# GpSimd's differences of the feed-forward input in a room of their own, begun ahead of the second half's transposes

## The chip, the cores and the metric

The kernel runs on one core of one Trainium2 chip. Its engines work side by side and meet at semaphores: TensorE (PE in the profile), VectorE (DVE), ScalarE (ACT), GpSimd (POOL) and SyncE (SP), whose queue issues the DMAs. The metric is the device time in microseconds of one execution.

## The reference, cut to what matters

One decoder layer on a sequence of 1024 rows and 1024 columns, in float32: RMS norm, stick-breaking attention with 16 heads and a cross-attention with 4, the output projection added to the residual, and then the part where the change lies:

```
x = x + jnp.concatenate([mix, cross], axis=-1) @ w_out[i]
x = x + swiglu(rms_norm(x, ffn_norm[i]), w_gate[i], w_up[i], w_down[i])
```

with `swiglu(h, g, u, d) = (silu(h @ g) * (h @ u)) @ d` and a feed-forward width of 2816, that is 11 chunks of two blocks of 128 hidden columns.

## The kernel before, in words

**Precision.** Each float32 matmul is made of three passes on operands cut into a high and a low part (high x high, high x low, low x high). ScalarE makes the high part by a Copy into another number format, VectorE or GpSimd the low part by a subtraction.

**The feed-forward input.** The normed x is transposed so that the hidden dimension lies on the partitions. It comes in two halves of 512 sequence rows: `f_h[0]`, `f_l[0]` (high and low of the first half) and `f_h[1]`, `f_l[1]` (second half), each with 8 slices `k` of 128 x 512. The first half's transposes stand between the matmuls of the output projection (`pe_project`, L1060), the second half's eight (`pe_turn`, L783) between those of the first gate and up products (`pe_first`, L1139). A transpose of either half reads rows that VectorE has scaled: `dve_scale` takes a reciprocal (L755) and a `tensor_scalar` of 128 x 1024 (L757) for each 128 rows. The second half's four scales stand on VectorE behind `dve_first_w` 0 to 3 (L1125, low parts of the first weights), and ahead of `dve_first_w` 4 to 7. PE waits for all four before the second half's first transpose.

**The sums.** From the second chunk on, gate and up products take 7 products instead of 8 (a Strassen-like scheme in Winograd's form), and for it four sums of the input are made once. With F11, F21 the slices k = 0 to 3 and 4 to 7 of the first half and F12, F22 those of the second half, in the program's names:

- `f11` = high + low of F11: `pool_f11` on GpSimd (L1196), four instructions
- `ft_x[1]` = F12 - F11 and `ft_x[3]` = F22 - F12 in `dve_second` (L1182, L1185), right behind each transpose of the second half
- `ft_x[2]` = `ft_x[3]` + `f11`: `dve_second_sums` (L1191), four instructions
- `f4` = F21 - F11 - `ft_x[3]`: `pool_f21` on GpSimd makes F21 (L1203) and takes `f11` away (L1207), four instructions each; `dve_f4` on VectorE (L1213) takes `ft_x[3]` away

For each of the four, ScalarE makes the high part (`act_f_high`, L1223) and VectorE the low part (`dve_f_low`, L1230), in the order 2, 1, 3, 4.

**What the next chunk waits for.** The weights of the second chunk come by four DMAs into `part_x[0]`. Two of them land in the room of `f11`, so SP may issue them only when `f11` is read for the last time: `sp_part` waits for `s_ts` >= 4 (the four sums, L1270) and for `s_tp` >= 12 (all twelve GpSimd instructions, L1271). The other two are behind them in SP's queue. `pool_sums` (L1286, L1289, L1290) then makes the weights' sums, VectorE the first low part (`dve_part_low`, L1322), and PE's first product of the loop follows (`pe_product`, L1354), behind `pe_first` of the second half. GpSimd's queue is: `pool_f11`, `pool_f21`, `pool_b_low` 0 (L1517, waits for ScalarE's `act_b_high` 0, L1513), `pool_sums`, `pool_last_sum` (L1300), three `pool_a_sum`. ScalarE's has `act_b_high` 0 and `act_a_high` 0 right behind `act_f_high` 2.

**Rooms.** `f4` lies in the room of `xn[2]` and `xn[3]`, the scaled rows that the second half's transposes read, so `pool_f21` waits for the last of those transposes. The order of the work on each engine is written out by hand; there is no planner.

Of the kernel before, what the change touches and what calls it, by code (L numbers as in the profile page):

```python
# [5 lines left out]
ALU = mybir.AluOpType  # L6
ACT = mybir.ActivationFunctionType
AX = mybir.AxisListType
F32 = mybir.dt.float32
# [3 lines left out]
P = 128  # L13
BANK = 512
# [4 lines left out]

def trunk(nc, x, mem, norms, w_mem_kv, w_out, w_gate, w_up, w_down, sb_w_in, out):  # L20
    _, S, D = x.shape
    NT = S // P
    KC = D // P
# [32 lines left out]
    with ExitStack() as ctx:  # L56
        cursor = [-(-nc.sbuf_base // 32) * 32]
        
        def at(name, shape, dt, off):
            return nc.alloc_sbuf_tensor_at(name, shape, dt, offset=off)  # L60
# [12 lines left out]
        def sem(name):  # L73
            return ctx.enter_context(nc.semaphore(name))
# [23 lines left out]
        o_at = cursor[0]  # L98
# [79 lines left out]
        f_h = [at("f_h0", [P, KC, BANK], F32R, qk_at), at("f_h1", [P, KC, BANK], F32R, h_at)]  # L178
        f_l = [at("f_l0", [P, KC, BANK], F32R, qk_at + 4 * ROW), at("f_l1", [P, KC, BANK], F32R, h_at + 16 * KB)]
# [17 lines left out]
                  3: (v0_at - 2 * ROW, v0_at), 4: (h_at + 32 * KB, h_at + 40 * KB)}  # L197
        f11 = at("f11", [P, 4, BANK], F32, low_at + 4 * KB)
        f12 = at("f12", [P, 4, BANK], F32, sum_at[1][0])
        f4 = at("f4", [P, 4, BANK], F32, raw_at)  # L200
        ft_x = {i: at(f"ft_x{i}", [P, 4, BANK], F32, a) for i, (_, a) in sum_at.items() if i < 4}
        ft_h = {i: at(f"ft_h{i}", [P, 4, BANK], F32R, a) for i, (a, _) in sum_at.items()}
        ft_l = {i: at(f"ft_l{i}", [P, 4, BANK], F32R, a) for i, (_, a) in sum_at.items()}

# [37 lines left out]
        s_xt = sem("x_transposed")  # L242
        s_xh = sem("x_high_done")
        s_xl = sem("x_low_done")
# [402 lines left out]
        s_op = sem("projection_ready")  # L647
# [24 lines left out]
        s_ts = sem("f_sums_by_vector")  # L672
        s_tp = sem("f_sums_by_gpsimd")
# [9 lines left out]
        flat = "p c n -> p (c n)"  # L683

        XU0 = 4 + 2 * KC + 1
# [384 lines left out]
        PROJECTED = 3 * NT + 1  # L1070
# [84 lines left out]
        def dve_first(dve, half, fb):  # L1155
            n = 2 * half + fb
            dve.wait_ge(s_sg, n + 1)
            dve.wait_ge(s_gp, 2 * n + 2)
            dve.tensor_tensor(a_x(0, BLOCKS.index((fb, half))), ps[:, 5 + 2 * fb], sig[:, :], ALU.mult
                              ).then_inc(s_bl, 1)  # L1160
# [13 lines left out]
        def dve_second(dve, c):  # L1174

            k, src, gain = c % 4, turn_ps(XU0 + KC + c), gains[:, 2, c:c + 1]
            dve.wait_ge(s_xh, XU0 + KC + c + 1)
            dve.scalar_tensor_tensor(f_l[1][:, c], src, gain, f_h[1][:, c].bitcast(F32), ALU.mult, ALU.subtract)
            if c < 4:
                if c == 0:  # L1180
                    dve.wait_ge(s_tp, 4)
                dve.scalar_tensor_tensor(ft_x[1][:, k], src, gain, f11[:, k], ALU.mult, ALU.subtract  # L1182
                                         ).then_inc(s_xl, 1)
            else:
                dve.scalar_tensor_tensor(ft_x[3][:, k], src, gain, f12[:, k], ALU.mult, ALU.subtract  # L1185
                                         ).then_inc(s_xl, 1)

        def dve_second_sums(dve):
            dve.wait_ge(s_xl, XU0 + 2 * KC)
            for k in range(4):  # L1190
                dve.tensor_tensor(ft_x[2][:, k], ft_x[3][:, k], f11[:, k], ALU.add).then_inc(s_ts, 1)  # L1191
# [6 lines left out]

        def pool_f21(pool):

            pool.wait_ge(s_xt, XU0 + 2 * KC)
            for k in range(4):
                pool.tensor_tensor(f4[:, k], f_h[0][:, 4 + k].bitcast(F32), f_l[0][:, 4 + k].bitcast(F32), ALU.add  # L1203
                                   ).then_inc(s_tp, 1)
            for k in range(4):
                pool.wait_ge(s_tp, 5 + k)
                pool.tensor_tensor(f4[:, k], f4[:, k], f11[:, k], ALU.subtract).then_inc(s_tp, 1)  # L1207

        def dve_f4(dve):
            dve.wait_ge(s_tp, 12)  # L1210
            dve.wait_ge(s_xl, XU0 + 2 * KC)
            f = f4[:, :, :].rearrange(flat)
            dve.tensor_tensor(f, f, ft_x[3][:, :, :].rearrange(flat), ALU.subtract).then_inc(s_ts, 1)  # L1213

        F_ORDER = (2, 1, 3, 4)

        def act_f_high(act, i):
            if i == 4:
                act.wait_ge(s_gp, G0)
                act.wait_ge(s_ts, 5)  # L1220
            else:
                act.wait_ge(s_ts, 4)
            act.activation(ft_h[i][:, :, :].rearrange(flat), (f4 if i == 4 else ft_x[i])[:, :, :].rearrange(flat),  # L1223
                           ACT.Copy).then_inc(s_uh, 1)

        def dve_f_low(dve, i):
            dve.wait_ge(s_uh, F_ORDER.index(i) + 1)
            if i == 3:
                dve.wait_ge(s_ts, 5)
            dve.tensor_tensor(ft_l[i][:, :, :].rearrange(flat), (f4 if i == 4 else ft_x[i])[:, :, :].rearrange(flat),  # L1230
                              ft_h[i][:, :, :].rearrange(flat).bitcast(F32), ALU.subtract).then_inc(s_ul, 1)
# [408 lines left out]
        def act_body(act, c, par, first=False, ahead=True):  # L1640
# [7 lines left out]
            if first:  # L1648
                act_f_high(act, 4)
# [151 lines left out]
        def _(pool):  # L1801
# [34 lines left out]
            for t in range(NT):  # L1836
                pool_part(pool, t)
            pool_f11(pool)
            pool_f21(pool)
            pool_b_low(pool, 0, 0, 0)  # L1840
            pool_sums(pool, 1, 0)
# [17 lines left out]
        def _(act):  # L1859
# [96 lines left out]
            for c in range(4, KC):  # L1956
                act_second(act, c)
            act_f_high(act, 2)
            act_b_high(act, 0, 0, 0)
            act_a_high(act, 0, 0, 0)  # L1960
            act_first(act, 0, 1)
            act_f_high(act, 1)
            act_f_high(act, 3)
            act_first(act, 1, 0)
# [19 lines left out]
        def _(dve):  # L1984
# [6 lines left out]
            for c in range(2 * KC):  # L1991
# [5 lines left out]
                if c in ROOT_AT:  # L1997
                    k = ROOT_AT[c]
# [94 lines left out]
            for c in range(5, KC):  # L2093
                dve_second(dve, c)
            dve_second_sums(dve)
            dve_f_low(dve, 2)
            dve_first(dve, 0, 1)
            dve_a_low(dve, 0, 0, 0)
            dve_f_low(dve, 1)
            dve_f4(dve)  # L2100
            dve_first(dve, 1, 0)
            dve_f_low(dve, 3)
            dve_part_low(dve, 1, 0, 0)
# [117 lines left out]
```

## Time and profile before

| | us |
|---|---|
| median of 3 runs | 1351.88 (1351.41 to 1352.13) |
| span of the profiled execution, first to last instruction | 1348.8 |
| PE busy | 1323.4 (98% of the span) |
| DVE, ACT, POOL busy | 1039.0, 685.7, 421.0 |
| PE idle before the loop's first product | 2.36 |

For the profiled execution only its span is given, and no whole time of its own; the median of the runs lies 3.1 above the span. A row of a timeline gives start and length in us; idle time before it and who ended it stand in brackets. Rows of one line that follow each other are merged, and the length then covers them all. Ends overlap the next start by some 0.07 us on VectorE and, by the modelled pipeline, by some 0.16 us on TensorE: the time an instruction takes from its queue is read from start to start.

### The profile page before, as it was taken

What the parts mean: (1) busy time and instruction counts of PE and PEld (TensorE: products, weight loads), DVE (VectorE), ACT (ScalarE), POOL (GpSimd) and SP (SyncE); (2) the same over time, 40 slices, a digit from 0 to 9 for tenths busy, and PEclk for the clock granted to TensorE, in tenths of its full rate; (3) what the DMA queues carried; (4) which work ended last, traced back from release to release, by engine and by line L of the source; (5) the groups of instructions that cost most, each with busy time, mean ns of one, the idle gap of its engine ahead of it and who ended that gap; (6) DMA issues with size and microseconds to landing.
All of it is one profiled execution on the core that took longest, in us unless ns stands there. A gap on an engine that the chain in (4) does not pass through costs nothing.

```text
span 1348.8 us, 20586 instructions
## 1 busy us (share of the span) xinstructions
PE 1323.4 (98%) x6854; PEld 1089.2 (81%) x6854; DVE 1039.0 (77%) x1222; ACT 685.7 (51%) x1202; POOL 421.0 (31%) x309
## 2 busy tenths in 40 slices
PE   7999999999999999899999999999999999999999
PEld 4877888888888888678888788888888888888887
DVE  6677889897988988985347877878777687877866
ACT  6676666666676666773245334333333334333341
POOL 1000000000000000313014955648465474654731
PEclk9999999999999999999999999999999999999999
DMA  7100101101000101103301221211212112121103
GB/s 249 32 24 17 35 22 33 30 16 31 23 25 27 34 17 47 47 17 117 102 17 44 74 68 50 64 55 39 70 39 71 61 39 70 31 72 56 52 32 125
DMA packets 90469, 69.92 MB, mean 52 GB/s; under 512 B 4144, under 2 KB 75824, under 8 KB 90416
## 3 DMA queue, kind: packets, MB, share of 16 engines
q1 hardware_dynamic: 90416, 69.24, 16.6%
q8 instruction: 31, 0.51, 0.2%
q14 instruction: 22, 0.18, 0.0%
HBM read 65.03 MB, written 4.19 MB: 51 GB/s over the span
## 4 chain that ended last, share of the span: by engine, by line
PE 90%; DVE 3%; POOL 3%; ACT 2%; issue 1%; DMA 1%; SPq 0%; DVEq 0%; POOLq 0%; ACTq 0%
PE ps L1354 27%; PE ps L337 17%; PE ps L1529 14%; PE ps L1060 8%; PE ps L391 5%; PE ps L375 5%; PE ps L365 4%; PE ps L306 3%; PE ps L1584 2%; PE ps L1139 1%; PE ps L843 1%; PE ps L783 1%; POOL f L1207 1%; PE ps L986 1%; PE ps L950 1%
## 5 line engine op out<-in xcount | busy, mean ns | idle before, releaser
L1539 DVE TENSOR_TENSOR x<-ps,x 128x2048 f32<-128x2048 f32 x70 | 160.2, 2289 | 93.3 <-PE ps L1529 93.3
L584 POOL TENSOR_TENSOR o_t<-o_t,pv_low 128x256 f32 x24 | 22.7, 946 | 469.9 <-ACT o_t L477 469.9
L1322 DVE TENSOR_TENSOR part_l<-part_x,part_h 128x512 fp32r<-128x512 f32 x140 | 141.6, 1036 | 26.5 <-POOL part_x L1300 17.9
L1517 POOL TENSOR_TENSOR bl<-bx_B,bh 128x512 fp32r<-128x512 f32 x70 | 91.9, 1313 | 195.0 <-ACT bh L1513 195.0
L337 PE MATMUL ps<-hh,w_h 128*128 128x512 f32 x336 | 140.5, 418 | 0.0
L465 ACT ACTIVATE a_h<-ps 128x256 fp32r<-128x256 f32 (+2 forms) x96 | 78.0, 812 | 121.7 <-PE ps L375 121.1
L337 PE MATMUL ps<-hh,w_l 128*128 128x512 f32 x336 | 132.0, 393 | 0.0
L337 PE MATMUL ps<-hl,w_h 128*128 128x512 f32 x336 | 131.3, 391 | 0.0
L1354 PE MATMUL ps<-ft_h,part_l 128*128 128x512 f32 x320 | 124.5, 389 | 0.0
L1354 PE MATMUL ps<-ft_h,part_h 128*128 128x512 f32 x320 | 124.5, 389 | 0.0
L1354 PE MATMUL ps<-ft_l,part_h 128*128 128x512 f32 x320 | 124.5, 389 | 0.0
L577 DVE TENSOR_TENSOR a_l<-ps,a_h 128x256 fp32r<-128x256 f32 (+2 forms) x96 | 91.5, 953 | 39.8 <-ACT a_h L465 39.6
L1365 ACT ACTIVATE kept<-ps 128x512 f32<-128x512 f32 x60 | 35.7, 595 | 160.9 <-PE ps L1354 160.9
L1529 PE MATMUL ps<-bh,ah 128*128 128x512 f32 x280 | 109.0, 389 | 0.5 <-DVE x L1539 0.5
L1529 PE MATMUL ps<-bl,ah 128*128 128x512 f32 x280 | 108.9, 389 | 0.0
L551 DVE TENSOR_TENSOR_SCAN fail<-fail,own 128x129 f32<-128x129 f32 (+3 forms) x128 | 105.2, 849 | 0.0
L1513 ACT ACTIVATE bh<-bx_B 128x512 fp32r<-128x512 f32 x70 | 44.2, 631 | 101.8 <-PE ps L1529 98.0
L1354 PE MATMUL ps<-f_h,part_h 128*128 128x512 f32 x240 | 93.5, 390 | 2.4 <-DVE part_l L1322 2.4
L1315 ACT ACTIVATE part_h<-part_x 128x512 fp32r<-128x512 f32 x140 | 83.0, 621 | 22.4 <-POOL part_x L1289 14.6
L1354 PE MATMUL ps<-f_l,part_h 128*128 128x512 f32 x240 | 93.4, 389 | 0.0
L1354 PE MATMUL ps<-f_h,part_l 128*128 128x512 f32 x240 | 93.4, 389 | 0.0
L564 DVE TENSOR_TENSOR succ<-fail,succ 128x256 f32<-128x256 f32 (+2 forms) x96 | 92.1, 960 | 0.3
(280 smaller groups left out, 3414.9 us busy)
## 6 DMA issues: line engine op xcount, KB each, us to landing
w_raw<-in_sb_w_in SPq DMA_DIRECT2D x52, 256.0 KB, 2.8
bx_B<-in_w_down SPq DMA_DIRECT2D x44, 256.0 KB, 3.1
part_x<-in_w_gate SPq DMA_DIRECT2D x40, 256.0 KB, 2.9
part_x<-in_w_up SPq DMA_DIRECT2D x40, 256.0 KB, 2.9
wo_raw<-in_w_out SPq DMA_DIRECT2D x20, 256.0 KB, 2.8
x_in<-in_x SPq DMA_DIRECT2D x8, 512.0 KB, 7.9
x<-in_x SPq DMA_DIRECT2D x16, 256.0 KB, 5.9
out<-x SPq DMA_DIRECT2D x16, 256.0 KB, 2.0
```

What stands on the lines that cost most here:

```text
L337: mm = pe.matmul(j_ps[:, 0], w[:, kc // 4, kc % 4], h[:, kc, half * BANK:(half + 1) * BANK], start=(kc == 0 and i == 0), stop=(kc == KC - ...
L465: act.activation(a_h[:, :, 0:w // P, col * P:(col + 1) * P], t_ps[:, :, 0:w].rearrange("p h (j q) -> p h j q", q=P), ACT.Copy).then_inc(s_ ...
L551: dve.tensor_tensor_scan(back, back, own[:, BANK - w:BANK + 1][:, ::-1], 0.0, ALU.mult, ALU.max).then_inc(s_scan, 1)
L564: done = dve.tensor_tensor(g, f[:, :, 1:w + 1], g, ALU.mult)
L577: dve.tensor_tensor(a_l[:, :, 0:w // P, c], t_ps[:, :, 0:w].rearrange("p h (j q) -> p h j q", q=P), a_h[:, :, 0:w // P, c].bitcast(F32), A ...
L1060: mm = pe.matmul(out_bank(i), o[k][t // 4][:, t % 4 * P:t % 4 * P + P], w[k][:, :], start=(at_ == 0 and j == 0), stop=(at_ == len(order) - ...
L1315: act.activation(part_h[p][:, :, :].rearrange(flat), part_x[m][p][:, :, :].rearrange(flat), ACT.Copy).then_inc(s_fh, 1)
L1322: dve.tensor_tensor(part_l[m][p][:, :, :].rearrange(flat), part_x[m][p][:, :, :].rearrange(flat), part_h[p][:, :, :].rearrange(flat).bitca ...
L1354: mm = pe.matmul(product_bank(m, p), w[:, k], g[:, k], start=(p in (0, 1, 3) and k == 0 and i == 0), stop=(k == 3 and i == 2), skip_group_ ...
L1517: pool.tensor_tensor(bl[(par + k) % 2][:, :], bx[B_OPS[k]][:, :], bh[(par + k) % 2][:, :].bitcast(F32), ALU.subtract).then_inc(s_bw, 1)
L1529: mm = pe.matmul(ps[:, t], g[:, t * P:(t + 1) * P], w[:, :], start=(k in (0, 4, 5) and i == 0), stop=(i == 2), skip_group_check=True)
L1539: dve.tensor_tensor(o, ps[:, 0:4], o, ALU.add).then_inc(s_x2, 1)
```

## The change: what it does

`pool_f21` writes to a new tensor `f21` at `o_at`, the room of `o_l[0]`, `o_l[1]` (low parts that the output projection reads) and later of `ft_h[2]`. It waits for the first half's last low part and for the end of the projection (`s_op` >= `PROJECTED`) instead of the second half's last transpose. `dve_f4` reads `f21` and writes `f4`, and stands right behind `dve_second_sums` on VectorE instead of behind `dve_f_low` 1. Since `f21` lies where `ft_h[2]` is written, `act_f_high` 2 now waits for `dve_f4` too. No instruction is added or taken away.

```diff
+        f21 = at("f21", [P, 4, BANK], F32, o_at)
...
         def pool_f21(pool):
-            pool.wait_ge(s_xt, XU0 + 2 * KC)
+            pool.wait_ge(s_xl, XU0 + KC)
+            pool.wait_ge(s_op, PROJECTED)
             for k in range(4):
-                pool.tensor_tensor(f4[:, k], f_h[0][:, 4 + k].bitcast(F32), f_l[0][:, 4 + k].bitcast(F32), ALU.add
+                pool.tensor_tensor(f21[:, k], f_h[0][:, 4 + k].bitcast(F32), f_l[0][:, 4 + k].bitcast(F32), ALU.add
                                    ).then_inc(s_tp, 1)
             for k in range(4):
                 pool.wait_ge(s_tp, 5 + k)
-                pool.tensor_tensor(f4[:, k], f4[:, k], f11[:, k], ALU.subtract).then_inc(s_tp, 1)
+                pool.tensor_tensor(f21[:, k], f21[:, k], f11[:, k], ALU.subtract).then_inc(s_tp, 1)
 
         def dve_f4(dve):
             dve.wait_ge(s_tp, 12)
             dve.wait_ge(s_xl, XU0 + 2 * KC)
-            f = f4[:, :, :].rearrange(flat)
-            dve.tensor_tensor(f, f, ft_x[3][:, :, :].rearrange(flat), ALU.subtract).then_inc(s_ts, 1)
+            dve.tensor_tensor(f4[:, :, :].rearrange(flat), f21[:, :, :].rearrange(flat),
+                              ft_x[3][:, :, :].rearrange(flat), ALU.subtract).then_inc(s_ts, 1)
...
         def act_f_high(act, i):
             if i == 4:
                 act.wait_ge(s_gp, G0)
-                act.wait_ge(s_ts, 5)
-            else:
-                act.wait_ge(s_ts, 4)
+            act.wait_ge(s_ts, 4 if i in (1, 3) else 5)
...
             dve_second_sums(dve)
+            dve_f4(dve)
             dve_f_low(dve, 2)
             dve_first(dve, 0, 1)
             dve_a_low(dve, 0, 0, 0)
             dve_f_low(dve, 1)
-            dve_f4(dve)
             dve_first(dve, 1, 0)
```

## Rows read from the trace of the kernel before

**Rows 1.** The page: busy time of each engine.

```profile
PE 1323.4 (98%) x6854; PEld 1089.2 (81%) x6854; DVE 1039.0 (77%) x1222; ACT 685.7 (51%) x1202; POOL 421.0 (31%) x309
```

**Rows 2.** Waits of PE: engine line waited for: us in total, times, longest.

```profile
PE ps L1354 <- DVE part_l L1322: 2.4, 1, 2.4
PE ps L1529 <- DVE x L1539: 0.5, 1, 0.5
```

**Rows 3.** The chain that ended last, around that wait: start us, us, what.

```profile
724.15 5.92 POOL f L1203 x4
730.08 7.97 POOL f L1207 x4
...
738.12 0.37 SPq L1277
...
738.59 3.46 DMA part_x<-in_w_gate
...
742.18 3.08 POOL part_x L1286
...
745.40 3.16 POOL part_x L1289
```

**Rows 4.** Timeline of PE: projection's end, first transpose, the wait's two sides.

```profile
701.57 0.39 PE L1060 MATMUL ps<-wo_h,o_l 128*128 128x512 f32 x1
701.79 0.39 PE L1139 MATMUL ps<-f_h,gw_h 128*128 128x512 f32 x1
...
708.60 0.60 PE L783 MATMUL ps<-ident,xn 128*128 128x128 f32 x4
...
748.88 0.39 PE L1139 MATMUL ps<-f_h,gw_l 128*128 128x512 f32 x1
751.62 0.50 PE L1354 MATMUL ps<-f_h,part_h 128*128 128x512 f32 x1 [2.36 <-DVE part_l L1322]
```

**Rows 5.** Timeline of DVE, behind the projection's end.

```profile
702.60 1.28 DVE L1125 TENSOR_TENSOR gw_l<-f_raw,gw_h 128x512 fp32r<-128x512 f32 x2
...
704.00 0.75 DVE L757 TENSOR_SCALAR xn<-x,rstd 128x1024 f32<-128x1024 f32 x1
704.66 0.16 DVE L755 RECIPROCAL rstd<-rms 128x1 f32<-128x1 f32 x1
...
706.58 0.75 DVE L757 TENSOR_SCALAR xn<-x,rstd 128x1024 f32<-128x1024 f32 x1
```

**Rows 6.** Timelines of POOL and DVE, both busy on SBUF.

```profile
728.34 1.74 POOL L1203 TENSOR_TENSOR f<-f_h,f_l 128x512 f32<-128x512 f32 x1
728.85 1.77 DVE L1191 TENSOR_TENSOR ft_x<-ft_x,f 128x512 f32<-128x512 f32 x1
730.04 1.73 POOL L1207 TENSOR_TENSOR f<-f,f 128x512 f32<-128x512 f32 x1
730.55 1.77 DVE L1191 TENSOR_TENSOR ft_x<-ft_x,f 128x512 f32<-128x512 f32 x1
```

**Rows 7.** The same engines: POOL alone, DVE's four sums, DVE with PSUM beside POOL.

```profile
690.43 5.04 POOL L1196 TENSOR_TENSOR f<-f_h,f_l 128x512 f32<-128x512 f32 x4 [44.08 <-DVE f_l L794]
726.27 6.05 DVE L1191 TENSOR_TENSOR ft_x<-ft_x,f 128x512 f32<-128x512 f32 x4
724.83 0.75 DVE L1178 SCALAR_TENSOR_TENSOR f_l<-ps,norms,f_h 128x512 fp32r<-128x512 f32 x1 [0.59 <-ACT f_h L1172]
```

**Rows 8.** DVE's groups by form: xcount, busy us, mean ns, idle before.

```profile
L564 DVE TENSOR_TENSOR succ<-fail,succ 128x1024 f32<-128x1024 f32 x48 | 58.9, 1227 | 0.0
L757 DVE TENSOR_SCALAR xn<-x,rstd 128x1024 f32<-128x1024 f32 x8 | 6.0, 753 | 0.3
```

**Rows 9.** Timeline of PE, two short waits and what followed.

```profile
557.30 0.41 PE L375 MATMUL ps<-ident,succ 128*128 128x128 f32 x2 [1.32 <-DVE v_s L541]
558.95 1.09 PE L375 MATMUL ps<-ident,succ 128*128 128x128 f32 x4 [1.24 <-DVE a_l L577]
...
561.11 0.63 PE L1060 MATMUL ps<-wo_h,o_h 128*128 128x512 f32 x1
561.54 0.63 PE L1060 MATMUL ps<-wo_l,o_h 128*128 128x512 f32 x1
```

**Rows 10.** Windows: length, busy of PE, PEld, DVE, ACT, POOL, granted clock, DMA.

```profile
560.00:561.00 1.00, 1.00 (x4) 0.81 (x3) 1.00 (x1) 1.00 (x3) 0.74 (x1) 0.50 0.00 0
562.50:564.00 1.50, 1.38 (x13) 1.24 (x12) 1.50 (x3) 1.03 (x2) 0.15 (x1) 1.00 0.26 76
```

**Rows 11.** Timelines of ACT and DVE in the stretch of the sums.

```profile
732.36 1.92 ACT L1223 ACTIVATE ft_h<-ft_x 128x2048 fp32r<-128x2048 f32 x1 [7.56 <-DVE ft_x L1191]
...
741.82 2.28 DVE L1213 TENSOR_TENSOR f<-f,ft_x 128x2048 f32<-128x2048 f32 x1
```

## The prediction

> **What bounds the kernel now.** The busy line comes first: PE is busy for 98% of the span [rows 1], so only PE's idle time can be won, and only work that stops PE costs. PE's list of waits is read next. Behind the projection it has two entries, 2.4 us for VectorE's `part_l` and 0.5 us for VectorE's `x` [rows 2]; nothing else stops PE there. The chain that ended last then tells why the 2.4 us arose: GpSimd's F21 and its differences run from 724.15 to 738.05, SP issues the weights' DMAs at 738.12, they take 3.46 us, and the weights' sums on GpSimd begin at 742.18 and run, through 745.40, up to the wait [rows 3]. PE's last first product starts at 748.88 and its next one at 751.62, after 2.36 us idle [rows 4]. The timelines of PE and VectorE around 702 to 709, where GpSimd's work is moved to, come last.
>
> **Part 1: what is taken from the chain.** GpSimd no longer works beside `dve_second_sums`. Those four take 6.05 us [rows 7], one every 1.70 us, and GpSimd's too come every 1.70 us [rows 6]: they take turns. Alone a GpSimd instruction takes 5.04 / 4 = 1.26 us [rows 7], and a VectorE one with two SBUF inputs some 0.60 to 0.64 (1.28 for two [rows 5]). So the sums shrink from 6.05 to about 2.5 us and end at 728.8 instead of 732.3, and `s_tp` >= 12 is met long before. Relative to PE's work the DMAs go out at 728.8 instead of 738.1, 9.3 us sooner.
>
> What is late next? `dve_f4` (2.28 us [rows 11]) now stands ahead of ScalarE's first `ft_h` (1.92 us, before at 732.36 [rows 11]), `act_b_high` 0 is behind that, and `pool_b_low` 0, which heads GpSimd's queue, behind that. High part 2 begins at about 728.8 + 2.3 = 731.1, `act_b_high` 0 is done at about 733.6. DMA data are there at 728.8 + 4.1 = 732.9 (738.12 to 742.18 gives the 4.1 [rows 3]), so b_low is the later of the two. It then takes turns with `dve_f_low` 2, and each of three weight sums takes turns with one VectorE operation of up to 2.3 us. I add them: `pool_b_low` ends at 736.3, the three sums at 744.9, `part_l` 0 at 746.8, where PE is ready at 749.3. The margin is 2.5 us, so the wait goes whole: **-2.4**. It costs the full 2.4 again only if this chain slips by 4.9. The other wait, 0.5 at 774, hangs on GpSimd's and VectorE's queues behind PE's first product, which keep their distance to it; I leave it, with 0.5 either way.
>
> **Part 2: what is put beside the scales.** GpSimd's eight instructions now start when the projection ends, at about 702.05: its last matmul starts at 701.57 and the next product at 701.79 [rows 4]. VectorE's queue there is: `gw_l` 2 and 3 (two SBUF inputs, from 702.60), four pairs of reciprocal and scale (the first scale at 704.00, the last from 706.58 to 707.33) [rows 5]. PE's first transpose of the second half, at 708.60 [rows 4], needs all four scales, so their slack is 708.60 - 707.33 = 1.27 us, of which about 0.1 goes for the semaphore.
>
> The two `gw_l` are the same kind as in rows 6 and take turns for certain: each 1.70 instead of about 0.6, +1.1 each, +2.2 (and some 0.1 for the phase). For the scales no row shows one beside GpSimd. The bounds: +0 each, as the row of VectorE with one SBUF input and PSUM, which takes its usual 0.75 beside GpSimd [rows 7]; and one turn each, a period of 1.70 to 1.76 instead of 0.86 (704.00 to 706.58 is three periods [rows 5]), +0.9 each. I take the upper bound: a scale moves 1024 columns in 753 ns where a two-input operation needs 1227 ns [rows 8], twice the rate of one path, so it must be using VectorE's second one as well. That is a choice, not a row.
>
> So six operations take turns with six GpSimd ones: 702.05 + 2 x 1.70 + 4 x 1.76 = 712.5, and with tail and semaphore PE starts its transpose at 712.6 instead of 708.60: **+4.0** of idle time on the path that sets the end (bounds +1.0 with scales unhindered, +4.3). All that PE does behind it moves by the same 4.0, `pe_first` to its end included, so Part 1's margins, counted against PE, stay. The moved work also makes `gw_l` 4 and 5 late (to 714 and 715.7) and with them the DMAs of the last two first weights, which wait for them on SP; PE needs those 6 us or more after its restart, so they cost nothing, 0.5 at worst.
>
> The page "SBUF — State Buffer" of the Trainium skill, section "Who interferes with whom", says that the pair of ports VectorE shares with GpSimd is an exclusive lock for a whole instruction, taken by a VectorE instruction with two SBUF inputs and by a `tensor_scalar` in its fast mode. The first half is what rows 6 show (1.70 for 0.60); of the second no run here shows anything, and by it the stall would be the 4.0 above. It speaks against this change.
>
> **Part 3: TensorE's clock.** At 557 to 559 PE was idle for 1.32 and 1.24 us with two transposes between [rows 9]. After that the granted clock read 0.50, 1.2 instead of 2.4 GHz, until it was back at 1.00 from 562.5 [rows 10], and 512-column matmuls came every 0.43 us (561.11 to 561.54 [rows 9]) instead of every 0.22 (701.57 to 701.79 [rows 4]). Some 3.4 us at half speed lose about 1.6. The 2.36 us wait at 749 brought no fall. The new wait is unbroken and longer than each of these, so I hold a fall likely; part of the slow time may lie in the idle time itself. Bounds 0 and +1.6; I take **+1.0**.
>
> **Sum.** -2.4 + 4.0 + 1.0 = +2.6. The span 1348.8 becomes 1351.4; the median lies 3.1 above the span of the profiled execution (whose whole time is not given), so 1354.5. Own range of this forecast: 1353.0 to 1356.0.
>
> **Rivals.**
>
> *Scales are not hindered (0.15).* Only the two `gw_l` lose, 2.3: the last scale ends at 709.6, PE stalls 1.1 and keeps its clock. -2.4 + 1.1 = -1.3: 1350.6, not slower. For it: the one-input row of [rows 7]. Against it: the rate of [rows 8]. It decides from the point at which a scale beside GpSimd takes less than 0.86 + 0.35 per pair; then the stall is under the 2.4 won.
>
> *It does just what it says (0.08).* Nothing is late at 708.6, the 2.4 goes and perhaps the 0.5 too: 1349.2. Against it: rows 6 hold for the two `gw_l` at least, though their 2.3 needs to shrink by half to vanish in the slack of 1.2. It would need GpSimd to start later than 703.
>
> *The moved load costs more (0.15).* VectorE enters the second half's slices late, ScalarE's table load and `act_second` 3 slip, a transpose waits for a bank; or the ScalarE path through `dve_f4` and `act_b_high` slips by over 2.5 and a part of the wait at the loop's start returns. Each is worth 1 to 2: 1356.0. Against it: the margins worked out above.
>
> **How the numbers follow.** The forecast has 0.62. A difference of 0.2% (2.7 us) is about what a measurement can tell from none; the border lies at 1354.58, in the middle of the forecast, which the clock term decides: half of 0.62 and most of the third rival are slower, 0.43; the other half, the first rival and a little of the second are within it, 0.49; faster 0.08. The range goes from the first rival to the third: 1350.4 to 1356.2.
>
> **What would show it.** PE's waits get an entry of about 4 us for the second half's first transpose (L783) on VectorE's `xn` (L757); the scales show over 1.2 us each instead of 0.75, `gw_l` 2 and 3 about 1.7; the 2.4 for `part_l` is gone; the four sums take about 2.5 in all; SP issues the four weight DMAs some 5 us ahead of the old 738.12 even with the 4 us shift; the granted clock is 0.50 somewhere in 710 to 717. A scale at 0.75 beside GpSimd proves the central step wrong; PE unmoved at 708.60 all of Part 2.

## The result

| | us |
|---|---|
| before, median of 7 runs | 1351.59 (1350.41 to 1352.59) |
| changed, median of 7 runs | 1354.98 (1353.76 to 1357.06) |
| ratio changed to before | 1.0024, 95% interval 1.0014 to 1.0033 |
| span of the profiled execution | 1353.2 (before 1348.8) |

The changed kernel is 3.2 us slower by the ratio (1.9 to 4.5); the medians are 3.4 apart. The forecast was 1354.5, in a range of 1350.4 to 1356.2.

### The profile page after: what moved, and what is told of

It is laid out like the page before. It is cut to its first block, busy times and chain, and to the rows that moved or that the text cites. A ratio compares the mean times of both kernels' runs of the same rounds, so it can differ in the third digit from the quotient of the medians.

```text
span 1353.2 us, 20587 instructions
## 1 busy us (share of the span) xinstructions
PE 1324.1 (98%) x6854; PEld 1090.1 (81%) x6854; DVE 1043.0 (77%) x1222; ACT 685.9 (51%) x1202; POOL 422.1 (31%) x309
## 4 chain that ended last, share of the span: by engine, by line
PE 91%; DVE 4%; ACT 2%; POOL 1%; issue 1%; DMA 0%; SPq 0%; DVEq 0%; POOLq 0%; ACTq 0%
PE ps L1354 27%; PE ps L338 17%; PE ps L1529 14%; PE ps L1061 7%; PE ps L392 5%; PE ps L376 5%; PE ps L366 4%; PE ps L307 3%; PE ps L1140 3%; PE ps L1584 2%; PE ps L844 1%; PE ps L784 1%; PE ps L987 1%; PE ps L951 1%; PE ps L287 0%
```

## The profile after

The list of PE's waits from 700 us on (in total, times, longest). It answers to [rows 2]: the 2.4 us for `part_l` is gone, a wait of 3.8 us for `xn` has come, and the small wait in the loop is now 0.6 + 0.2 instead of 0.5.

```profile
PE ps L784 <- DVE xn L758: 3.8, 1, 3.8
PE ps L1529 <- DVE x L1539: 0.6, 1, 0.6
PE ps L1529 <- DVE A L1440: 0.2, 1, 0.2
```

VectorE's timeline behind the projection's end, against [rows 5]. The two `gw_l` take 3.04 us together instead of 1.28, and each scale 1.56 to 1.59 instead of 0.75. The last scale starts at 710.74 where it started at 706.58.

```profile
702.52 3.04 DVE L1126 TENSOR_TENSOR gw_l<-f_raw,gw_h 128x512 fp32r<-128x512 f32 x2
705.49 0.15 DVE L756 RECIPROCAL rstd<-rms 128x1 f32<-128x1 f32 x1
705.68 1.59 DVE L758 TENSOR_SCALAR xn<-x,rstd 128x1024 f32<-128x1024 f32 x1
...
710.74 1.56 DVE L758 TENSOR_SCALAR xn<-x,rstd 128x1024 f32<-128x1024 f32 x1
```

GpSimd's timeline of the same stretch: it pays as well, 6.39 us for four additions instead of the 5.04 of [rows 7].

```profile
702.03 6.39 POOL L1205 TENSOR_TENSOR f<-f_h,f_l 128x512 f32<-128x512 f32 x4 [6.64 <-PE ps L1061]
708.38 6.74 POOL L1209 TENSOR_TENSOR f<-f,f 128x512 f32<-128x512 f32 x4
```

PE's timeline: the transpose that started at 708.60 [rows 4] starts at 712.45. The matmuls behind it come every 0.43 us, and the loop's first product follows the last first product without a gap, at 755.48 instead of 751.62.

```profile
712.45 1.09 PE L784 MATMUL ps<-ident,xn 128*128 128x128 f32 x4 [3.77 <-DVE xn L758]
...
714.19 0.63 PE L1140 MATMUL ps<-f_h,gw_l 128*128 128x512 f32 x1
714.62 0.63 PE L1140 MATMUL ps<-f_h,gw_h 128*128 128x512 f32 x1
...
755.26 0.39 PE L1140 MATMUL ps<-f_h,gw_l 128*128 128x512 f32 x1
755.48 0.39 PE L1354 MATMUL ps<-f_h,part_h 128*128 128x512 f32 x1
```

The windows of that stretch (the third number from the end of a row, ahead of DMA share and GB/s, is the granted clock; 1.00 is 2.4 GHz, 0.50 is 1.2 GHz): the clock fell while PE stood idle and came back during 716 to 718.

```profile
708.00:710.00 2.00, 0.68 (x3) 0.22 (x2) 1.97 (x3) 0.00 (x0) 2.00 (x2) 1.00 0.00 0
710.00:712.00 2.00, 0.00 (x0) 0.00 (x0) 1.96 (x3) 0.00 (x0) 2.00 (x3) 0.73 0.00 0
712.00:714.00 2.00, 1.55 (x6) 1.49 (x7) 2.00 (x3) 0.42 (x1) 2.00 (x2) 0.50 0.00 0
714.00:716.00 2.00, 2.00 (x6) 1.42 (x6) 2.00 (x2) 0.84 (x2) 1.12 (x1) 0.50 0.36 104
716.00:718.00 2.00, 2.00 (x9) 1.76 (x8) 0.99 (x2) 1.01 (x2) 0.00 (x0) 0.56 0.58 174
718.00:720.00 2.00, 2.00 (x13) 1.64 (x12) 1.41 (x2) 1.00 (x3) 0.00 (x0) 1.00 0.33 116
```

VectorE and SP, where the wait for `part_l` came from: the four sums take 2.50 us instead of 6.05 [rows 7], and the weights' DMAs go out right behind them, 2.9 us ahead of the old 738.12 [rows 3] though all of PE's work here is 6.4 us late.

```profile
732.66 2.50 DVE L1192 TENSOR_TENSOR ft_x<-ft_x,f 128x512 f32<-128x512 f32 x4
735.07 2.28 DVE L1214 TENSOR_TENSOR f<-f,ft_x 128x2048 f32<-128x2048 f32 x1
...
741.55 0.68 DVE L1160 TENSOR_TENSOR even<-ps,sig 128x512 f32<-128x512 f32 x1
...
751.20 1.69 DVE L1322 TENSOR_TENSOR part_l<-part_x,part_h 128x512 fp32r<-128x512 f32 x1 [1.25 <-POOL part_x L1290]
```

```profile
714.01 2.06 SPq L1107 DMA_DIRECT2D f_raw<-in_w_up  x2
...
735.18 2.02 SPq L1277 DMA_DIRECT2D part_x<-in_w_gate  x4
```

**The sum by rows.** PE's first product behind the projection starts at 701.72 (before 701.79), so the two executions stand side by side up to there. PE's transpose is 3.85 late (712.45 - 708.60). The last first product is 6.38 late (755.26 - 748.88), so the slow clock cost 2.5 more. The loop's first product is 3.86 late (755.48 - 751.62), so about 2.5 came back with the wait for `part_l` (2.36 and a restart). From there to the end the changed kernel takes 1353.2 - 755.48 = 597.7 against 1348.8 - 751.62 = 597.2, of which 0.3 are in the loop's small waits and 0.2 are not placed. Together 4.4, the difference of the spans.

## The experiments

There are two sets of runs, each beside runs of the kernel before: experiments 1 to 4 (before: median 1351.53 of 33) and 5 and 6 (before: 1351.35 of 11). "Faster", "over" and "under" go by the ratios. All edits are to the changed kernel. "Early" is what starts at the projection's end; `NS` is the count of `s_xn` behind the last scale.

**1. All eight behind the scales.**

```diff
             pool.wait_ge(s_op, PROJECTED)
+            pool.wait_ge(s_xn, NS)
```

> The changed kernel with one wait more: GpSimd's eight instructions start when VectorE has written the last of the four scales (about 707.3). Theory: GpSimd and VectorE take turns on the way to SBUF, and only the turns beside gw_l 2, 3 and the four scales stop PE. Then the wait of 3.8 for xn goes, TensorE's clock stays at 1.00 there, gw_l 4 and 5 (now beside GpSimd) take 1.7 each and stop nobody, the four sums stay at 2.5 in all, the old 2.4 wait for part_l stays away: 2.4 under the kernel before, about 1349.2. Rival: the new room, or VectorE's f4 ahead of ScalarE's high part, costs by itself: no less than the kernel before.

Measured: 1348.95 us median of 11, ratio 0.9983 (0.9974 to 0.9992), 2.3 us faster than before. VectorE's timeline: scales at 0.75 again, and of its operations with two SBUF inputs only `gw_l` 4 to 7 beside GpSimd (2.39 for the first two, 2.55 for the last two, where 1.7 each was expected). PE's waits from 600 us on show nothing for `xn` or `part_l`:

```profile
706.79 0.75 DVE L758 TENSOR_SCALAR xn<-x,rstd 128x1024 f32<-128x1024 f32 x1
707.46 2.39 DVE L1126 TENSOR_TENSOR gw_l<-f_raw,gw_h 128x512 fp32r<-128x512 f32 x2
```

```profile
PE ps L1530 <- DVE x L1540: 0.6, 1, 0.6
PE ps L1530 <- DVE A L1441: 0.2, 1, 0.2
```

The gain is, within its interval (1.1 to 3.5), the whole of the wait of 2.36 that the chain had caused; the room and the new order cost nothing that a run can tell. This version is faster than the kernel before, and the changed kernel is slower than it.

**2. Two early.**

```diff
             for k in range(4):
+                if k == 2:
+                    pool.wait_ge(s_xn, NS)
                 pool.tensor_tensor(f21[:, k], ...
```

> As the changed kernel, but only the first two of GpSimd's eight instructions start at the projection's end, the other six behind the last scale. Theory: two turns, beside gw_l 2 and 3, 1.1 us each, of which 1.2 are slack: PE waits 1.0 to 1.1 for xn, the scales take 0.75, the clock stays 1.00: -2.4 + 1.1 = -1.3, about 1350.3. Rival (only the scales are hurt, the two-input operations are not): as with none early, 1349.2.

Measured: 1349.67 us median of 11, ratio 0.9984 (0.9975 to 0.9993), 2.2 us faster than before. The execution is 1.6 us later at the projection's end, so its rows are read against each other. GpSimd's first two instructions, VectorE's rows and PE's wait, 0.48 and not 1.0 to 1.1:

```profile
703.71 2.99 POOL L1207 TENSOR_TENSOR f<-f_h,f_l 128x512 f32<-128x512 f32 x2 [6.65 <-PE ps L1061]
```

```profile
704.21 3.05 DVE L1126 TENSOR_TENSOR gw_l<-f_raw,gw_h 128x512 fp32r<-128x512 f32 x2
707.37 0.75 DVE L758 TENSOR_SCALAR xn<-x,rstd 128x1024 f32<-128x1024 f32 x1
```

```profile
710.85 0.63 PE L784 MATMUL ps<-ident,xn 128*128 128x128 f32 x4 [0.48 <-DVE xn L758]
```

The two turns cost 1.77 (3.05 - 1.28) instead of 2.2, since GpSimd's first instruction had run for 0.5 us (703.71) when VectorE came to the first `gw_l` (704.21); the scales stay at 0.75. Two-input operations are hurt, which the rival denied. The medians of experiments 1 and 2 are too close (0.7 us, intervals of 1.2 either way) to tell them apart by time; the trace does.

**3. Four early.**

```diff
+            pool.wait_ge(s_xn, NS)
             for k in range(4):
                 pool.wait_ge(s_tp, 5 + k)
```

> As the changed kernel, but only GpSimd's four additions start at the projection's end, the four subtractions behind the last scale. Theory: four turns, two beside gw_l and two beside scales (1.6 instead of 0.75), so PE waits 2.1 for xn; with the clock kept -2.4 + 2.1 = -0.3, about 1351.3, and with a fall of the clock up to 1.7 more, 1353. Rival (a scale has a price of its own from the first turn on, or all four are slowed alike): a wait over 3.

Measured: 1352.19 us median of 11, ratio 1.0003 (0.9994 to 1.0012), between the 1351.3 and the 1353 expected. Exactly the two scales beside the third and fourth addition are slow, and PE waits 2.15, where 2.1 was expected:

```profile
707.20 1.59 DVE L758 TENSOR_SCALAR xn<-x,rstd 128x1024 f32<-128x1024 f32 x1
...
708.90 0.75 DVE L758 TENSOR_SCALAR xn<-x,rstd 128x1024 f32<-128x1024 f32 x1
```

```profile
710.66 0.69 PE L784 MATMUL ps<-ident,xn 128*128 128x128 f32 x4 [2.15 <-DVE xn L758]
```

Its windows show a fall of the clock too, though the wait was shorter than the 2.36 of the kernel before, which had none (second fence, the kernel before):

```profile
710.00:712.00 2.00, 1.34 (x6) 1.19 (x7) 2.00 (x3) 0.61 (x2) 1.41 (x1) 0.77 0.00 0
712.00:714.00 2.00, 2.00 (x7) 1.50 (x6) 2.00 (x3) 0.65 (x2) 2.00 (x3) 0.50 0.52 136
```

```profile
750.00:760.00 10.00, 8.38 (x37) 6.91 (x38) 8.50 (x6) 4.47 (x6) 8.69 (x5) 1.00 0.36 107
```

**4. PE's wait filled.**

```diff
                             if c == 0:
+                                for _ in range(16):
+                                    pe.matmul(ps[:, 1], gw_h[:, 0, 0, 0], f_h[0][:, 0], start=True, stop=True)
                                 pe.wait_ge(s_ssq, squares_before(NS))
```

> The changed kernel, and PE gets 16 matmuls of 512 columns whose result nobody reads, right ahead of the second half's first transpose, where it would wait (16 x 0.227 = 3.6 us). Theory: the time of the changed kernel is its 3.8 wait plus a lost clock of 2.6 us. With the wait filled the clock stays 1.00 and the transpose starts at about the same 712.4: 1.6 to 2.0 over the kernel before, about 1353.4, 2.6 under the changed one. Rival (the fall of the clock has another cause than PE's idle time): as the changed kernel, 4.0 or more over the kernel before.

Measured: 1352.61 us median of 11, ratio 1.0007 (0.9998 to 1.0016). The scales are as slow as in the changed kernel and the transpose starts as late, but the clock stays at 1.00 (a row each of PE's timeline and of the windows):

```profile
712.59 0.63 PE L784 MATMUL ps<-ident,xn 128*128 128x128 f32 x4 [0.21 <-DVE xn L758]
```

```profile
712.00:714.00 2.00, 1.79 (x11) 1.27 (x10) 2.00 (x2) 0.75 (x2) 2.00 (x2) 1.00 0.00 0
```

By the ratios the changed kernel lies 1.0024 / 1.0007, some 2.3 us, above it: the price of the slow clock, caused by PE's idle time. The two ratios come from different sets and each is open by about 1.2 us either way, so the 2.3 alone would prove little; and 0.9 over before is less than the 1.6 to 2.0 expected, though its interval reaches from -0.3 to 2.2. The rows carry the conclusion better: the transpose is as late and the clock is not slow, and the loop's first product starts at 753.12 instead of 755.48, 2.4 us sooner.

**5. The room and the order, without the early start.**

```diff
         def pool_f21(pool):
-            pool.wait_ge(s_xl, XU0 + KC)
+            pool.wait_ge(s_xt, XU0 + 2 * KC)
             pool.wait_ge(s_op, PROJECTED)
```

> The changed kernel with GpSimd's old start: it waits for the second half's last transpose again; the new room and VectorE's f4 behind the sums stay. Theory: the early start brought both the loss and the gain. Without it nothing stops the scales (no wait for xn, clock kept), but the sums take turns again (6.05 us in all), f4 waits for GpSimd until 738, and ScalarE's high parts and GpSimd's pool_b_low are now behind f4: the wait for part_l grows from 2.4 to 6 to 8, so 4 to 6 us over the kernel before, about 1356. Rival (the gain is in the room or in VectorE's order, not in the start): 2.4 under the kernel before, or no difference.

Measured: 1356.62 us median of 5, ratio 1.0045 (1.0031 to 1.0059), 6 us over before (4.2 to 8.0), as expected in size. The place was another. `dve_f4` does wait for GpSimd, 3.67 us and until 735.81 where 738 was expected, but it holds back `dve_first` (0, 1) behind it, and PE waits for that in the middle of its first products (a row of VectorE's timeline, one of PE's waits):

```profile
735.81 2.29 DVE L1214 TENSOR_TENSOR f<-f,ft_x 128x2048 f32<-128x2048 f32 x1 [3.67 <-POOL f L1209]
```

```profile
PE ps L1140 <- DVE even L1160: 4.8, 1, 4.8
```

The clock fell behind this wait as well, which the expectation did not have (windows):

```profile
742.00:744.00 2.00, 0.98 (x2) 0.83 (x3) 2.00 (x4) 2.00 (x2) 2.00 (x2) 0.64 0.00 0
744.00:746.00 2.00, 2.00 (x6) 1.57 (x5) 2.00 (x2) 2.00 (x3) 1.86 (x2) 0.51 0.01 4
```

There is no wait for `part_l`, which was expected to grow to 6 to 8: PE's own delay hid it (it ends at 753.60, the loop's first product starts at 755.43). So a start ahead of the sums is what makes the new order possible, and the new order alone is bad.

**6. Six early.**

```diff
             for k in range(4):
+                if k == 2:
+                    pool.wait_ge(s_xn, NS)
                 pool.wait_ge(s_tp, 5 + k)
```

> As the changed kernel, but the last two of GpSimd's eight instructions are held back until the last scale. Theory: a turn counts only where VectorE has something before the transpose that needs the way, and that is six operations (two gw_l, four scales); the seventh and eighth stand beside gw_l 4 and 5, which nobody waits for. So PE waits 3.7 to 3.8 as in the changed kernel: 3.4 over the kernel before with the same fall of the clock, 1.8 with none. Rival (every early instruction costs its share, eight of them 3.8): 2.6 to 2.9 of wait.

Measured: 1355.40 us median of 7, ratio 1.0031 (1.0020 to 1.0042), 4.2 us over before (2.7 to 5.7) where 3.4 was expected. The clock falls as in the changed kernel (0.50 from 712 to 718), and PE waits exactly as with eight early:

```profile
712.51 1.09 PE L784 MATMUL ps<-ident,xn 128*128 128x128 f32 x4 [3.77 <-DVE xn L758]
```

The seventh and eighth cost nothing. Early instructions against PE's wait for `xn`: 0, 2, 4, 6, 8 give none, 0.48, 2.15, 3.77, 3.77. From two to six each one adds 0.8, the length by which a scale grows (1.59 - 0.75 = 0.84). Of the 1.77 that the first two cost, the slack of 1.27 hides all but 0.5.

**All runs by one stretch.** From PE's first product behind the projection to the loop's first product, read from each run's timeline of PE. This leaves out what differs between executions ahead of the change; it is one execution each.

| | us | against before |
|---|---|---|
| before | 49.83 | |
| changed | 53.76 | +3.93 |
| 1, behind the scales | 47.31 | -2.52 |
| 2, two early | 47.99 | -1.84 |
| 3, four early | 51.21 | +1.38 |
| 4, wait filled | 51.33 | +1.50 |
| 5, room only | 53.82 | +3.99 |
| 6, six early | 53.85 | +4.02 |

All lie within the intervals of the ratios but experiment 5, whose executions took 6.1 us more by the ratio; its profiled one is the fastest of five, and where the others lost more is not known.

## Why the prediction was right

**Part 1, -2.4.** Right. The wait for `part_l` went whole in every version in which GpSimd started ahead of the sums, and with the margin worked out: in the changed kernel `part_l` 0 ends at 752.89, 2.6 us ahead of the loop's first product at 755.48, where 2.5 was expected. SP issued the DMAs 2.9 us ahead of the old 738.12 and not some 5, because the clock had moved PE's work by 6.4 and not by 4: 9.3 - 6.4 = 2.9. Missing was a look at `dve_first` (0, 1), which PE also waits for and which stands behind `dve_f4`: in experiment 5 it, and not `part_l`, was what came late. In the changed kernel it stands at 741.55 and PE does not wait for it.

**Part 2, +4.0.** Right in mechanism and size: 3.85 by the transpose's start. The term that no row had priced, the scale beside GpSimd, took the upper bound: 0.81 to 0.84 more each, 3.3 in all, where 0.9 each was taken. The reason given for that bound is weaker than it sounds: 1227 against 753 ns [rows 8] is a factor of 1.6, and the runs measure the turns and not the path behind them. The two `gw_l` added 1.76 and not 2.2 and a bit, because their first turn was not a whole one: read one by one they take 1.35 and 1.78, as GpSimd had started 0.5 ahead of the first. The count from 702.05 had that in it (they end at 705.56, by the count at 705.45), so the +4.0 holds; the first rival, which took 2.3 for them and a stall of 1.1, had them too dear (0.48 in experiment 2). Slack 1.27 was as read. The Trainium skill's page "SBUF — State Buffer", section "Who interferes with whom", lists `tensor_scalar` among the VectorE instructions that can take the pair of ports shared with GpSimd; the trace agrees, 1.59 beside GpSimd against 0.75 alone.

**Part 3, +1.0.** Mis-sized. The clock fell, as held likely, but the slow time was not the 3.4 us of [rows 10]: by the windows it began 1.08 us ahead of 712 (mean 0.73 in 710 to 712) and ended 1.76 us behind 716 (mean 0.56 in 716 to 718), 6.8 us in all and 5.3 of them behind PE's restart at 712.45, and it cost 2.5, outside of the stated bounds of 0 and 1.6; experiment 4 gives 2.4 for it. What failed was to carry the length of one earlier fall over to a longer wait. With 2.5 in place of 1.0 the sum is +4.1, and the spans differ by 4.4.

**How near the number came.** That is in part luck. The forecast missed the median by 0.5 us (1354.5 for 1354.98) but the span by 1.8 (1351.4 for 1353.2). In every execution with both numbers on record the whole time lies 1.75 to 1.88 above the span. The forecast added 3.1, since the profiled execution of the kernel before was a fast one: with 1.8 on its span it took about 1350.6 (an estimate), 1.0 under the median of 1351.59, while the profiled execution of the changed kernel is its median. The 1.3 too much made up for most of the clock term. It also explains why the spans differ by 4.4 and the medians by 3.4. A smaller fall of the clock in the executions without a trace does not: the mean clock of all seven changed ones is 0.995 to 0.997, with 0.997 for the profiled one, and 6.8 us at half clock in 1353 lower the mean by 0.0025.

**The rivals.** Scales unhindered: refuted by their 1.59. Just what it says: that is experiment 1, which it takes a later start to reach. The dearer load: the late `gw_l` 4 and 5 and the late DMAs (issued from 714.01 on) stopped nobody.

## What to carry to other kernels

Work moved into the idle time of an engine is not free when that engine takes turns at SBUF with a busy one: count the operations on the other engine that stand between the new place and the next thing the bottleneck waits for, and give each one turn (here 0.84 to 1.1 us). GpSimd's work is best put where VectorE reads PSUM (0.75 beside it, [rows 7]) or where VectorE's results are not due; a wait on the due result (here one on the last scale) turned +3.2 us into -2.3. Where TensorE's idle time grows by a few us, price the slow clock behind it too: here it was two thirds of the stall itself (2.5 of 3.8).

## What was not expected of the hardware

A `tensor_scalar` of one SBUF tile suffers from GpSimd like an operation with two: the scales start every 1.67 to 1.70 us beside it, the four sums every 1.70 [rows 6]. A `scalar_tensor_tensor` on PSUM and one SBUF input does not (0.75 beside GpSimd, [rows 7]). That the slow clock could last 5.3 us beyond PE's restart (712.45 to about 717.8) was not seen in the trace of the kernel before, whose one fall ended 3.4 us behind the restart at 558.95. And the length of one wait does not decide it: 2.15 us were followed by a fall in experiment 3, 2.36 in the kernel before by none.
